# Attention scores of a hybrid decoder over all 128 contraction rows, from keys stored twice with zero rows

**Trace summary.** The page is one execution under the profiler, slowest core; times in us unless marked ns, Lnnn a source line. Parts: engine busy times, 40 slices in busy tenths (PEclk is TensorE's granted clock), DMA queues, the critical chain, the costliest instruction groups (busy, mean ns, idle before and its releaser), DMA issues.

```text
span 942.1 us, 12971 instructions
## 1 busy us (share of the span) xinstructions
PE 921.4 (98%) x4203; PEld 760.3 (81%) x4203; DVE 732.9 (78%) x1286; ACT 440.5 (47%) x615; POOL 28.1 (3%) x55
## 2 busy tenths in 40 slices
PE   7899999999999999999999999999899999999996
PEld 6688888888888888888888888888777888888885
DVE  5988888777756988887779888787767579888884
ACT  6444353455544443535455353444556464443532
POOL 1000000000000000000000000000411000000000
PEclk9899999999999999999999999999999999999998
DMA  8666565539624665656457565664450177565621
GB/s 279 203 189 203 182 198 177 179 113 328 226 65 156 227 211 174 197 185 200 152 176 236 187 193 187 195 206 135 137 176 1 45 268 244 179 214 178 199 97 70
DMA packets 122101, 168.83 MB, mean 179 GB/s; under 512 B 8588, under 2 KB 98772, under 8 KB 122068
## 3 DMA queue, kind: packets, MB, share of 16 engines
q1 hardware_dynamic: 121936, 168.35, 54.7%
q10 hardware_dynamic: 132, 0.04, 0.0%
HBM read 167.31 MB, written 1.05 MB: 179 GB/s over the span
## 4 chain that ended last, share of the span: by engine, by line
PE 87%; DVE 5%; DMA 2%; ACT 2%; issue 1%; POOL 1%; SPq 1%; DVEq 0%; POOLq 0%; ACTq 0%
PE acc L1115 29%; PE proj L1099 18%; PE proj L1100 18%; PE proj L1101 18%; DVE scratch L783 2%; DMA raw_in<-in_w_ff_in 1%; DVE in_lo L711 1%; DMA raw_out<-in_w_ff_out 1%; DVE out_lo L718 1%; PE tp L1163 1%; PE tp L1150 1%; PE proj L1291 1%; PE acc L1291 1%; ACT in_hi L424 1%; POOL scratch L399 1%
## 5 line engine op out<-in xcount | busy, mean ns | idle before, releaser
L1099 PE MATMUL proj<-in_hi,xT_hi 128*128 128x512 f32 x848 | 332.6, 392 | 0.5 <-DVE xT_lo L766 0.4
L1101 PE MATMUL proj<-in_hi,xT_lo 128*128 128x512 f32 x848 | 330.5, 390 | 0.0
L1100 PE MATMUL proj<-in_lo,xT_hi 128*128 128x512 f32 x848 | 330.5, 390 | 0.0
L711 DVE TENSOR_TENSOR in_lo<-raw_in,in_hi 128x1024 fp32r<-128x1024 f32 x212 | 250.9, 1224 | 40.0 <-ACT in_hi L424 39.8
L424 ACT ACTIVATE in_hi<-raw_in 128x1024 fp32r<-128x1024 f32 x212 | 212.7, 1050 | 14.4 <-PE proj L1101 6.2
L783 DVE STREAM_TRANSPOSE scratch<-gated 32x128 f32<-32x128 f32 x640 | 193.5, 302 | 8.3
L468 ACT ACTIVATE gated<-proj,rstd 128x256 f32<-128x256 f32 x88 | 41.7, 473 | 336.8 <-PE proj L1101 336.6
L1099 PEld LDWEIGHTS proj<-in_hi,xT_hi 128*128 128x128 f32 x848 | 159.6, 188 | 35.6 <-issue 1.3
L1101 PEld LDWEIGHTS proj<-in_hi,xT_lo 128*128 128x128 f32 x848 | 159.4, 188 | 33.5
L1100 PEld LDWEIGHTS proj<-in_lo,xT_hi 128*128 128x128 f32 x848 | 159.5, 188 | 32.3
L718 DVE TENSOR_TENSOR out_lo<-raw_out,out_hi 128x1024 fp32r<-128x1024 f32 x96 | 113.8, 1222 | 12.9 <-ACT out_hi L432 11.5
(11 more groups left out here) (105 smaller groups left out, 467.9 us busy)
## 6 DMA issues: line engine op xcount, KB each, us to landing
raw_in<-in_w_ff_in SPq DMA_DIRECT2D x352, 256.0 KB
raw_out<-in_w_ff_out SPq DMA_DIRECT2D x88, 512.0 KB, 4.0
raw_in<-in_conv_w_in SPq DMA_DIRECT2D x24, 512.0 KB
raw_in<-in_attn_w_qkv SPq DMA_DIRECT2D x12, 512.0 KB
raw_out<-in_conv_w_out SPq DMA_DIRECT2D x8, 512.0 KB, 5.6
raw_out<-in_attn_w_o SPq DMA_DIRECT2D x8, 512.0 KB, 3.3
x<-in_x SPq DMA_DIRECT2D x2, 512.0 KB, 4.7
scratch<-in_ln_final SPq DMA_DIRECT2D x1, 512.0 KB, 4.6
```

What stands on the lines that cost most here:

```text
L711: dve.tensor_tensor(in_lo[:, slot, 2 * q:2 * q + 2, :], raw_in[:, 2 * q:2 * q + 2, :], in_hi[:, slot, 2 * q:2 * q + 2, :].bitcast(F32), AL ...
L1099: pe.matmul(proj[t][:, :], x_hi, in_hi[:, slot, k, :], start=(k == 0), stop=False)
L1100: pe.matmul(proj[t][:, :], x_hi, in_lo[:, slot, k, :], start=False, stop=False)
L1101: last = pe.matmul(proj[t][:, :], x_lo, in_hi[:, slot, k, :], start=False, stop=(k == KD - 1))
```

**Old kernel.**

| what | measured |
|---|---|
| the profiled execution: its time, its span | 943.97 us, 942.1 us |
| PE busy over the span | 921.4 us, 98% |
| DVE busy, ACT busy, POOL busy | 732.9, 440.5, 28.1 us |
| the chain that ended last, by engine | PE 87%, DVE 5%, ACT 2%, POOL 1% |
| one 128x512 projection matmul as a step of that chain, usual | 0.23 us |
| the same between 679 and 681 us | 0.43 us |
| 16 scores of 128 columns (groups 0 and 1) in the chain | 1.64 us |
| POOL's rotary addition, 128x128: alone, beside DVE's split of weights | 0.42, 1.39 us |

**Computes.**

```
q, k, v = split(rmsnorm(x) @ w_qkv)            # 16, 4 and 4 heads of 64
q, k = rope(q), rope(k)
s = q @ k.T / 8, masked to the last 128 keys   # four query heads share one key head
p = softmax(concat([s, sink]))[..., :-1]
x = x + (p @ v) @ w_o
```

**Modification.** The rotary step writes each key head once (`k_tok`, 256 columns instead of 512). ACT then writes the transposed keys into two zero-padded tiles, one with the heads on rows 0 to 63 and zeros below, one with the heads on rows 64 to 127 and zeros above, in four copies for each block of 128 tokens. POOL clears both tiles (128x2048) once, in the stage ahead of attention. A score multiplies all 128 rows of a query tile, which holds two heads, by the padded tile of the head wanted. To make room, `qT` is kept as three rotating chunks of 512 columns, and `o_tok` has one buffer instead of two.

```diff
 def rope_writes(n):
-    return 4 * n if n <= 2 else 8 + 2 * (n - 2)
+    return 2 * n
+
+def q_chunk(half, t):
+    return (2 * half + t) % 3
...
-        kd_tok = scratch[:, 1024:2048].rearrange("p (t n) -> p t n", t=NT)
-        o_tok = kd_tok
-        qT = scratch[:, 2560:4608].rearrange("p (h n) -> p h n", h=NQ // 2)
-        kT = scratch[:, 4608:5632].rearrange("p (h n) -> p h n", h=NKV)
+        k_tok = scratch[:, 1024:1536].rearrange("p (t n) -> p t n", t=NT)
+        o_tok = scratch[:, 1024:1536]
+        qT = scratch[:, 2048:3584].rearrange("p (c h n) -> p c h n", c=3, h=HALF)
+        kT_both = scratch[:, 3584:5632]
+        kT = [scratch[:, 3584:4608].rearrange("p (h n) -> p h n", h=NKV),
+              scratch[:, 4608:5632].rearrange("p (h n) -> p h n", h=NKV)]
...
-                if n < 2:
-                    dst = kd_tok[:, n, :].rearrange("p (h c e d) -> p c h e d", h=heads, c=2, e=2)
-                    dsts = [dst[:, 0], dst[:, 1]]
-                else:
-                    dsts = [q_tok[:, n % 2, :].rearrange("p (h e d) -> p h e d", h=heads, e=2)]
-                for to in dsts:
-                    pool.tensor_tensor(to[:, :, 0, :], a[:, :, 0, :], b[:, :, 1, :], ALU.subtract).then_inc(rope_out, 1)
-                    pool.tensor_tensor(to[:, :, 1, :], a[:, :, 1, :], b[:, :, 0, :], ALU.add).then_inc(rope_out, 1)
+                tok = k_tok[:, n, :] if n < 2 else q_tok[:, n % 2, :]
+                to = tok.rearrange("p (h e d) -> p h e d", h=heads, e=2)
+                pool.tensor_tensor(to[:, :, 0, :], a[:, :, 0, :], b[:, :, 1, :], ALU.subtract).then_inc(rope_out, 1)
+                pool.tensor_tensor(to[:, :, 1, :], a[:, :, 1, :], b[:, :, 0, :], ALU.add).then_inc(rope_out, 1)
...
+                if m + 1 < len(STAGES) and STAGES[m + 1] == ATTN:
+                    pool.memset(kT_both, 0.0).then_inc(k_pads_ready, 1)
...
-                        to = kT[:, :, t * P:(t + 1) * P] if n < 2 else \
-                            qT[:, HALF * (n // 2 - 1):HALF * (n // 2), t * P:(t + 1) * P]
-                        act.activation(to, tp4[t], ACT.Copy).then_inc(qkT_ready, 1)
+                        if n >= 2:
+                            act.activation(qT[:, q_chunk(n // 2 - 1, t), :, :], tp4[t], ACT.Copy).then_inc(qkT_ready, 1)
+                            return
+                        if n == 0:
+                            act.wait_ge(k_pads_ready, 1)
+                        for to in range(2):
+                            for of in range(2):
+                                last = act.activation(kT[to][to * HD:(to + 1) * HD, of::2, t * P:(t + 1) * P],
+                                                      tp4[t][of * HD:(of + 1) * HD, 0:2, :], ACT.Copy)
+                        last.then_inc(qkT_ready, 1)
...
-                        if b >= 2:
-                            dve.wait_ge(o_ps_T, b - 1)
-                        dve.tensor_tensor(o_tok[:, t, :].rearrange("p (h d) -> p h d", d=HD),
+                        if b >= 1:
+                            dve.wait_ge(o_ps_T, b)
+                        dve.tensor_tensor(o_tok.rearrange("p (h d) -> p h d", d=HD),
...
-                        transpose_rows((kd_tok if n < 2 else q_tok)[:, n % 2, :], n % 2, qk_ps)
+                        if n < 2:
+                            transpose_rows(k_tok[:, n, :], n, qk_ps, 2)
+                        else:
+                            transpose_rows(q_tok[:, n % 2, :], n % 2, qk_ps)
...
                         for n, h in enumerate(heads):
-                            ps = slice(HD * (h % 2), HD * (h % 2) + HD)
                             last = pe.matmul(scores[g // 6][g % 2][:, n * keys:(n + 1) * keys],
-                                             qT[ps, h // 2, t * P:(t + 1) * P], kT[ps, h // 4, 0:keys],
+                                             qT[:, q_chunk(h // 8, t), h % 8 // 2, :], kT[h % 2][:, h // 4, 0:keys],
                                              start=True, stop=True)
```

More of the change, by code:

```diff
@@ L184, in build @@
         q_tok = scratch[:, 0:1024].rearrange("p (t n) -> p t n", t=NT)
-        kd_tok = scratch[:, 1024:2048].rearrange("p (t n) -> p t n", t=NT)
-        o_tok = kd_tok
-        v_tok = scratch[:, 2048:2560].rearrange("p (t n) -> p t n", t=NT)
-        qT = scratch[:, 2560:4608].rearrange("p (h n) -> p h n", h=NQ // 2)
-        kT = scratch[:, 4608:5632].rearrange("p (h n) -> p h n", h=NKV)
+        k_tok = scratch[:, 1024:1536].rearrange("p (t n) -> p t n", t=NT)
+        o_tok = scratch[:, 1024:1536]
+        v_tok = scratch[:, 1536:2048].rearrange("p (t n) -> p t n", t=NT)
+        qT = scratch[:, 2048:3584].rearrange("p (c h n) -> p c h n", c=3, h=HALF)
+        kT_both = scratch[:, 3584:5632]
+        kT = [scratch[:, 3584:4608].rearrange("p (h n) -> p h n", h=NKV),
+              scratch[:, 4608:5632].rearrange("p (h n) -> p h n", h=NKV)]
         pT = scratch[:, 5632:6656].rearrange("p (s n) -> p s n", s=2)
@@ L245, in build @@
         pads_ready = sem("pads_ready")
+        k_pads_ready = sem("k_pads_ready")
         c_ready = sem("c_ready")
@@ L1159, in transpose_hidden, with transpose_rows @@
                 last.then_inc(hT_ps, 1)
-            def transpose_rows(rows_of, bank, done):
-                for n in range(HALF):
+            def transpose_rows(rows_of, bank, done, blocks=HALF):
+                for n in range(blocks):
                     last = pe.transpose(tp[bank][:, n * P:(n + 1) * P], rows_of[:, n * P:(n + 1) * P], ident[:, :])
@@ L1328, in transpose_o @@
                             pe.wait_ge(probT_ready, 9 if b == 2 else 12)
-                        transpose_rows(o_tok[:, b % 2, :], oT_ps[b], o_ps_T)
+                        transpose_rows(o_tok, oT_ps[b], o_ps_T)
                     queries(1, 0)
```

**Predicted.** TensorE was taken to bound the attention stage. Gains of 4.9, 0.4 and 3.9 us made 9.2; less a new wait of 1 to 1.5 and about 1 returned, net about 7: 936.2 us, between 933.6 and 939.6.

**After the run.** New time over old: 0.9922, so faster.

The changed kernel takes 936.53 us (median of 6 runs, 935.22 to 937.49), the kernel before 943.13 us in the same set (6 runs). The ratio of the two is put at 0.9922, with a 95% interval from 0.9911 to 0.9933; the medians alone give 0.9930. So the kernel is 0.7 to 0.8% faster. The profiled execution has a span of 933.7 us where the one before had 942.1 us. These 8.4 us are more than the 6.6 us between the medians.

A forecast was written before the change was run, and what follows sets the result against it.

The forecast's parts named there:

- TensorE bounds the stage, so what leaves its chain leaves the time: Attention stage: TensorE is busy nearly throughout from 660 to 745 us, so time taken off its chain shortens the kernel.
- The wait for the keys and the slow clock go, 4.9 us, and four transposes fewer give 0.4: Before the first scores: halved key additions end TensorE's 3.2 us wait and about 1.7 us at slow clock; fewer transposes, 0.4.
- Going to 64 rows and back costs 3.9 us: Between scores and projections: ten returns to 128 contraction rows and eight entries to 64 cost about 3.9 us, saved by full-row scores.
- The 0.24: Cost per entry to 64 rows: four scores of 256 columns take 1.06 us where they should take 0.82.
- A new wait of 1 to 1.5 us: At the third transpose: TensorE waits 1 to 1.5 us as GpSimd's additions for the first queries are slowed.
- The slowing that was feared: VectorE's share of the output-weight split falls beside GpSimd's additions for the first queries and slows them, as the keys were slowed.
- About 1 us given back as waits by VectorE and ScalarE where scores come sooner: Around 695 and 720 us: VectorE and ScalarE, nearly full there, return about 1 us of the gain as waits.
- The clearing of the tiles and the rotating buffers cost nothing: Padded tiles are cleared a stage before attention and the rotating buffers are free in time; no cost was counted.

**Why the prediction was right.**

The kernel went from 943.13 to 936.53 us because TensorE lost two kinds of time in which it did no work of the attention. The first is a standstill for the rotated keys with a slow clock behind it: in the traces the stretch from the start of the attention stage to the first scores fell from 23.80 to 19.04 us, 4.8 us, which is this time and 0.4 us for four transposes fewer, less 0.6 us for a new wait. The second is the passages between 128 and 64 contraction rows: the stretch behind fell from 72.61 to 69.58 us, 3.0 us. With GpSimd's doubled additions put back alone, only the first stretch grew again, to 22.67 us, and that kernel took 939.15 us. With 64-row scores put back alone, only the second, to 72.62 us, and that kernel took 939.96 us; the kernel before took 944.05 us in the set of these two.

- **TensorE bounds the stage, so what leaves its chain leaves the time: right.** The stage is 7.8 us shorter in the trace; the interval of the ratio, 0.9911 to 0.9933, gives 6.3 to 8.4 us for the whole kernel.

- **The wait for the keys and the slow clock go, 4.9 us, and four transposes fewer give 0.4: right in mechanism; the size holds for the execution traced.** In the changed kernel GpSimd is done with the second block of keys at 674.6 us, just when TensorE comes: its transposes of the keys begin at 674.46 us with those of the first block.

```profile
673.14 1.44 POOL L404 TENSOR_TENSOR scratch<-gated 128x128 f32<-128x128 f32 x1
...
674.46 0.62 PE L1176 MATMUL tp<-ident,scratch 128*128 128x128 f32 x4
```

  The 4.9 and 0.4 us, less the new wait of 0.6 us, make 4.7 us of the 4.8 measured. The clock from 675 to 680 us is 1.00, which is full speed, 2.4 GHz; in the kernel before it was 0.50, the lower level of 1.2 GHz, from 678 to 681 us, where the projection steps took 0.43 us, nearly twice 0.23. That the standstill brought the low clock was shown by filling it with 28 transposes of the identity in the kernel before: the clock stayed at 1.00, and from the keys' second transposes to the first scores it took 7.77 us instead of 9.49, 1.7 us less as forecast. The wait itself varies with the landing of weights. In three other traces with doubled additions (put back alone, put back with the 64-row scores, and in the kernel before with its standstill filled) GpSimd's fourth took 0.42 us instead of 1.40, and in the two without the filling TensorE stood still for 2.4 us and not 3.2. So the 4.9 us, read from one trace, are on the high side; between two kernels of one set, both with 64-row scores, the doubled additions cost 3.2 us (939.96 and 943.18 us).

- **GpSimd was late because VectorE worked beside it: the rows agree.** An addition of 128x128 took 0.42 us alone and 1.39 us while VectorE split weights. The Trainium skill's "GPSIMD Engine Reference", section "Specifications", says that GpSimd shares its SBUF interfaces with VectorE and meets contention with VectorE instructions that have two SBUF inputs. The splits are of that kind, and the traces agree: the fourth addition for the second block of keys took 1.40 us beside a split in the kernel before, and 0.42 us in three kernels where VectorE stood idle when it began, because the next weights had landed late.

- **Going to 64 rows and back costs 3.9 us: right mechanism, a little too large.** Per entry it was 0.19 us (four scores of 256 columns 1.06 to 0.87 us) and not 0.24. The 0.24 took half of the 1.64 us of sixteen scores of 128 columns, 0.82 us, for what four of 256 columns cost by themselves. But those sixteen overlap: eight use rows 0 to 63 and eight rows 64 to 127, and the second eight start 0.55 us after the first, when three of the first are still to start. From 688.1 to 688.3 us the trace has seven of them under way at once, and in the changed kernel never more than four. Within one eight the starts behind the second are 0.11 us apart, as over 128 rows, where all sixteen take 1.78 us. So the change loses 0.14 us on each sixteen. Eight times 0.19 + 0.20, and twice 0.20 - 0.14, make 3.2 us; the second stretch shows 3.0 us in the changed kernel and 3.3 us in the one with doubled additions. With the scores back at 64 rows the weight loads stood idle again at each border, for no reason but issue. The Trainium skill's "TensorEngine Tiling (Array Packing)", section "Key Properties", says that a change of tiling mode, not of the tile alone, drains TensorE. The trace agrees in what it shows: in the kernel before, the first weight load behind 64-row scores starts at 695.19 us, when the scores from 694.13 us have all but ended after 1.13 us, while in the changed kernel it starts at 694.15 us with the scores running from 693.50 to 694.53 us. That it is the tiling mode, and not another property of the 64-row form, no run here separates. The kernel before:

```profile
694.13 1.13 PE L1291 MATMUL acc<-scratch 64*128 64x256 f32 x4
695.19 0.19 PEld L1099 LDWEIGHTS proj<-in_hi,xT_hi 128*128 128x128 f32 x1 [0.33 <-issue]
```

  The changed kernel:

```profile
693.50 1.03 PE L1306 MATMUL acc<-scratch 128*128 128x256 f32 x4
694.15 0.19 PEld L1112 LDWEIGHTS proj<-in_hi,xT_hi 128*128 128x128 f32 x1
```

- **A new wait of 1 to 1.5 us, since VectorE's split of output weights falls beside GpSimd's additions for the first queries: right in its place, wrong in its reason, and too large.** These additions took 0.74 us each, as alone. The changed kernel's timeline has the cause (start us, us, engine, line, operation):

```profile
676.81 3.11 ACT L613 ACTIVATE scratch<-tp 64x256 f32<-64x256 f32 x8
...
679.95 2.01 ACT L438 ACTIVATE out_hi<-raw_out 128x1024 fp32r<-128x1024 f32 x2
...
681.04 2.36 DVE L731 TENSOR_TENSOR out_lo<-raw_out,out_hi 128x1024 fp32r<-128x1024 f32 x2 [1.68 <-ACT out_hi L438]
```

  The eight key copies held ScalarE for 3.1 us, so its split of output weights began at 679.95 us and VectorE's at 681.04, when GpSimd had just ended (680.87). The slowing that was feared exists: in the kernel before with its standstill filled, which has no such copies, VectorE's split began at 681.62 us and the second of these additions, begun at 681.76, took 1.72 us. The wait that came, 0.4 us with 0.2 us of slower transposes, had another source: the last query weights arrived by DMA at 675.83 us and passed through both splits and the rotary step. In the kernel with 64-row scores, the same up to that point, ScalarE could begin on them at 674.81 us instead of 675.85, the trace has no such wait and the first part is 0.6 us shorter, so it hangs on when the weights land.

- **About 1 us given back as waits by VectorE and ScalarE where scores come sooner: too large.** The steps promise 3.2 us and the stretch shows 3.0 to 3.3, so at most 0.2 us came back, although VectorE was busy 4.93 of 5 us from 690 to 695 us. This and the larger size of the passages cancelled, as 3.9 less 1 is close to the 3.0 measured; ahead of the first scores the sum gave about 4 us and the traces 4.8. So the traces show 7.8 us where 7 were forecast, while the medians lie 6.6 us apart: that 936.2 us came within 0.4 us of the 936.53 us measured is partly luck.

- **The clearing of the tiles and the rotating buffers cost nothing: borne out to within 0.5 us.** The stage with the clearing took 182.2 to 182.5 us in four traces, 182.02 and 182.15 us in the two without. With both main parts undone, but clearing, four key copies and rotating buffers kept, the kernel took 943.18 us, a ratio of 0.9987 to the kernel before (0.9975 to 1.0000).

What the runs leave open: with the doubled additions put back alone, the kernel took 0.9922 to 0.9960 of the kernel before, which overlaps with the 0.9911 to 0.9933 of the changed kernel. By the ratios the two are 1.8 us apart, by the traces of the stage 3.4 us. Three of its six executions had a mean granted clock of 0.996 or 0.997, as high as in the changed kernel (0.994 to 0.996), so that they probably had no slow clock behind the standstill; the traced one had 0.992. How often the slow clock comes, no run here shows.

**What to carry to other kernels.**

On an engine that is busy throughout, look in the chain for steps that take longer than their neighbours of the same shape: a projection of 0.43 us among ones of 0.23 marked a passage between matmul forms in one place and a slow clock in another, and both were worth removing. Rows of zeros that keep a contraction at 128 rows saved 0.39 us on each four scores of 256 columns that stand between full-height matmuls. On sixteen scores whose two row halves had overlapped they saved only 0.06 us, so look for such an overlap before it is given up. A wait on the busiest engine is to be priced with the slow clock that can follow it: in the trace before, 3.2 us of standstill cost 4.9.

**What was unexpected of the hardware.**

- Transposes of the identity alone kept the granted clock at 1.00: 28 of them in 3.06 us in place of the standstill.
- Sixteen scores of 128 columns take 1.64 us over 64 rows and 1.78 us over 128 rows, both at full clock, though the starts are 0.11 us apart in either form (over 64 rows within one row half, 0.21 us once behind its first). The scores of the second row half start while three of the first are still to start, and this overlap outweighs the passage.
- For the same 128x128, GpSimd's additions took 2.51 us beside two of VectorE's splits, which ended 0.33 us before it did, 0.42 us each with VectorE idle, and 1.38 to 1.43 us each beside the four splits of the second block (in the kernel before; in the changed kernel 2.52, 0.42, then 1.37 and 1.44 us).
